# Running the per-layer-embedding and LN2 tail of one tile inside the expert loop of the next

## The diff under test

Four things are done. The tail of tile t (`fprime_steps`) becomes a generator that runs one instruction after each of the chunks 2 to 127 of the expert loop of tile t+1; the last tile's tail runs alone. Its input `r2p` stays in SBUF between tiles, its transposes are in float32, and it has a PSUM tile of its own. In the building of G, `P2g` is made in two steps, a compare on VectorE and a scaling on ScalarE; every second eviction of G goes to VectorE, and a barrier follows. In the mixer the conv LayerNorm is placed before the attention, and the two LN1 blocks are interleaved. The LayerNorm rows are loaded for every tile instead of once.

```diff
                         for tt in range(TB):
...
-                            dve("tensor_scalar", [iota_b.b, I2T.b, gT.b], [P2g[i2].b], out=P2g[i2].t[:, tt, :],
-                                in0=iota_b.t[:], scalar1=I2T.t[:, t_:t_ + 1], scalar2=gT.t[:, t_:t_ + 1],
-                                op0=ALU.is_equal, op1=ALU.mult)
+                            dve("tensor_scalar", [iota_b.b, I2T.b], [P2[i2].b], out=P2[i2].t[:, tt, :],
+                                in0=iota_b.t[:], scalar1=I2T.t[:, t_:t_ + 1], scalar2=None, op0=ALU.is_equal)
+                            act("activation", [P2[i2].b, gT.b], [P2g[i2].b], out=P2g[i2].t[:, tt, :],
+                                in_=P2[i2].t[:, tt, :], func=AF.Copy, scale=gT.t[:, t_:t_ + 1])
                         for g4 in range(TB // 4):
...
-                            act("copy", [pg.b], [gbufs[sbi]], out=G.t[:, tk + g4 * 4:tk + g4 * 4 + 4, :], in_=pg.t[:])
+                            if g4 % 2 == 0:
+                                act("copy", [pg.b], [gbufs[sbi]], out=G.t[:, tk + g4 * 4:tk + g4 * 4 + 4, :],
+                                    in_=pg.t[:])
+                            else:
+                                dve("tensor_copy", [pg.b], [gbufs[sbi]], out=G.t[:, tk + g4 * 4:tk + g4 * 4 + 4, :],
+                                    in_=pg.t[:])
...
+                    S.barrier([sem_ld, sem_dbg] + sem_lp)
...
+        def fprime_steps(mtp, st_, ps_f):
...
+            ld(pleg, pleg_s.rearrange("p (k c) -> p k c", k=8), extra=[depA], k=0)
+            ld(plep, plep_s.rearrange("p (k c) -> p k c", k=2), k=1)
+            ld(pT, pT_s.rearrange("p (k t) -> p k t", k=2)[:, :, t0p:t0p + MT], k=2)
+            ld(ln2g, ln2g_d[0:1, :].to_broadcast([128, 1024]), k=3)
+            ld(ln2b, ln2b_d[0:1, :].to_broadcast([128, 1024]), k=3)
+            yield
...
+            for b in range(2):
+                for j in range(8):
+                    tr(psf_tr[:, j, :], r2p[b].t[:, j * 128:(j + 1) * 128], ident_f.t[:], [r2p[b].b, ident_f.b],
+                       [ps_f.b])
+                    yield
+                act("copy", [ps_f.b], [r2T.b], out=r2T.t[:], in_=psf_tr)
+                yield
+                for half in range(2):
+                    for kc in range(8):
+                        mm(ps_f.t[:, half, :], r2T.t[:, kc, :], pleg.t[:, kc, half * 512:(half + 1) * 512], kc == 0,
+                           kc == 7, [r2T.b, pleg.b], [ps_f.b])
+                        yield
+                for hh in range(2):
+                    act("activation", [ps_f.b], [sg.b], out=sg.t[:, hh * 512:(hh + 1) * 512], in_=ps_f.t[:, hh, :],
+                        func=AF.Sigmoid)
+                    yield
...
+                yield from ln_steps(st_, sg.t[:], sg.b, ln2g, ln2b, o_sb.t[:], o_sb.b, f"f{b}")
+                S.dma("sp", sem_st, out_d[t0p + b * 128:t0p + (b + 1) * 128, :], o_sb.t[:], reads=[o_sb.b])
+                yield
...
+                    fstep()
                     emit_H(0)
                     for c in range(128):
                         if c + 1 < 128:
                             emit_H(c + 1)
                         emit_V(c)
-                    S.barrier([sem_ld, sem_dbg] + sem_U + sem_lp)
+                        if c >= 2:
+                            fstep()
+                    while fgen is not None:
+                        fstep()
+                    for b in range(2):
+                        dve("scalar_tensor_tensor", [x1_sb.b, bacc[2 * b], bacc[2 * b + 1]], [r2p[b].b],
+                            out=r2p[b].t[:], in0=x1_sb.t[:, b, :], scalar=ALPHA,
+                            in1=acc.t[:, 2 * b:2 * b + 2, :].rearrange("p a b -> p (a b)"), op0=ALU.mult, op1=ALU.add)
+                    S.barrier([sem_ld, sem_dbg, sem_st] + sem_U + sem_lp)
```

More of the change, by code:

```diff
@@ L267, in build @@
         clb = sbt(es, "clb", [128, 4])
[L268 to L271, removed]
         keysT = sbt(es, "keysT", [128, 16, 128], BF16)
@@ L315, in build @@
         ld(clb, clb_d[:, :])
[L316 to L319, removed]
         ld(keysT, keysT_s.rearrange("p (h n) -> p h n", h=16), extra=[depA])
@@ L367, in build, with ln_steps @@
             S.barrier([sem_ld])
-        def layer_norm(stack, r, g, b_, out_ap, out_buf, tag):
+        def ln_steps(stack, r_ap, r_b, g, b_, out_ap, out_buf, tag):
             stats = sbt(stack, "st_" + tag, [128, 2, 6])
@@ L373, in layer_norm, with run_interleaved @@
             for i in range(2):
-                dve("bn_stats", [r.b], [stats.b], out=stats.t[:, i, :], in_=r.t[:, i * 512:(i + 1) * 512])
+                dve("bn_stats", [r_b], [stats.b], out=stats.t[:, i, :], in_=r_ap[:, i * 512:(i + 1) * 512])
+                yield
             dve("bn_aggr", [stats.b], [mv.b], out=mv.t[:], in_=stats.t[:])
+            yield
             dve("tensor_scalar", [mv.b], [rstd.b], out=rstd.t[:], in0=mv.t[:, 1:2], scalar1=EPS, scalar2=None,
                 op0=ALU.add)
+            yield
             act("activation", [rstd.b], [rstd.b], out=rstd.t[:], in_=rstd.t[:], func=AF.Ln)
+            yield
             act("activation", [rstd.b], [rstd.b], out=rstd.t[:], in_=rstd.t[:], func=AF.Exp, scale=-0.5)
-            dve("tensor_scalar", [r.b, mv.b, rstd.b], [r.b], out=r.t[:], in0=r.t[:], scalar1=mv.t[:, 0:1],
+            yield
+            dve("tensor_scalar", [r_b, mv.b, rstd.b], [r_b], out=r_ap, in0=r_ap, scalar1=mv.t[:, 0:1],
                 scalar2=rstd.t[:, 0:1], op0=ALU.subtract, op1=ALU.mult)
-            dve("tensor_tensor", [r.b, g.b], [r.b], out=r.t[:], in0=r.t[:], in1=g.t[:], op=ALU.mult)
-            dve("tensor_tensor", [r.b, b_.b], [out_buf], out=out_ap, in0=r.t[:], in1=b_.t[:], op=ALU.add)
+            yield
+            dve("tensor_tensor", [r_b, g.b], [r_b], out=r_ap, in0=r_ap, in1=g.t[:], op=ALU.mult)
+            yield
+            dve("tensor_tensor", [r_b, b_.b], [out_buf], out=out_ap, in0=r_ap, in1=b_.t[:], op=ALU.add)
+            yield
+        def run_interleaved(gens):
+            gens = list(gens)
+            while gens:
+                for g_ in list(gens):
+                    try:
+                        next(g_)
+                    except StopIteration:
+                        gens.remove(g_)
+        def layer_norm(stack, r, g, b_, out_ap, out_buf, tag):
+            run_interleaved([ln_steps(stack, r.t[:], r.b, g, b_, out_ap, out_buf, tag)])
         def phase_M(mt):
@@ L398, in phase_M @@
                 ld(x_sb, x_d[t0:t0 + MT, :].rearrange("(b p) d -> p b d", p=128), k=4)
+                ln1g = sbt(pe_, "ln1g", [128, 1024])
+                ln1b = sbt(pe_, "ln1b", [128, 1024])
+                ld(ln1g, ln1g_d[0:1, :].to_broadcast([128, 1024]), k=4)
+                ld(ln1b, ln1b_d[0:1, :].to_broadcast([128, 1024]), k=4)
+                x_sb.b.w = ln1g.b.w = ln1b.b.w
                 ps_qkv = pst(pe_, "ps_qkv", [128, 2, 512])
@@ L450, in phase_M @@
                         func=AF.Identity, bias=convb.t[:, cc:cc + 1], scale=1.0)
+                for cc in range(4):
+                    mm(ps_stat.t[:, 0, :], ones_m.t[:], cacc[cc].t[:], cc == 0, cc == 3, [ones_m.b, cacc[cc].b],
+                       [ps_stat.b])
+                for cc in range(4):
+                    act("activation", [cacc[cc].b], [ysq.b], out=ysq.t[:], in_=cacc[cc].t[:], func=AF.Square)
+                    mm(ps_stat.t[:, 1, :], ones_m.t[:], ysq.t[:], cc == 0, cc == 3, [ones_m.b, ysq.b], [ps_stat.b])
+                act("copy", [ps_stat.b], [mean_sb.b], out=mean_sb.t[:], in_=ps_stat.t[:, 0, :])
+                dve("tensor_tensor", [mean_sb.b], [ysq.b], out=ysq.t[:], in0=mean_sb.t[:], in1=mean_sb.t[:], op=ALU.mult)
+                dve("scalar_tensor_tensor", [ps_stat.b, ysq.b], [rstd_c.b], out=rstd_c.t[:], in0=ps_stat.t[:, 1, :],
+                    scalar=EPS, in1=ysq.t[:], op0=ALU.add, op1=ALU.subtract)
+                act("activation", [rstd_c.b], [rstd_c.b], out=rstd_c.t[:], in_=rstd_c.t[:], func=AF.Ln)
+                act("activation", [rstd_c.b], [rstd_c.b], out=rstd_c.t[:], in_=rstd_c.t[:], func=AF.Exp, scale=-0.5)
+                for cc in range(4):
+                    dve("tensor_tensor", [cacc[cc].b, mean_sb.b], [cacc[cc].b], out=cacc[cc].t[:], in0=cacc[cc].t[:],
+                        in1=mean_sb.t[:], op=ALU.subtract)
+                    dve("tensor_tensor", [cacc[cc].b, rstd_c.b], [cacc[cc].b], out=cacc[cc].t[:], in0=cacc[cc].t[:],
+                        in1=rstd_c.t[:], op=ALU.mult)
+                    act("activation", [cacc[cc].b, clg.b, clb.b], [catT.b], out=catT.t[:, 4 + cc, :], in_=cacc[cc].t[:],
+                        func=AF.Silu, scale=clg.t[:, cc:cc + 1], bias=clb.t[:, cc:cc + 1])
                 for b in range(2):
@@ L533, in phase_M @@
                     act("copy", [ps_tr.b], [catT.b], out=catT.t[:, 0:4, b * 128:(b + 1) * 128], in_=ps_tr.t[:, 0:4, :])
[L535 to L553, removed]
@@ L554, in phase_M @@
                 if dbg is not None and mt == 0:
```

(144 more changed lines are left out.)

## What the kernel has to compute

```python
def reference(x, p, positions, ...):
    for i in range(DEPTH):
        h = x @ w_in[i]
        ...
        attn = sliding_window_attention(q, k, v, sinks[i])
        conv = conv_group(ca, cg, ...)          # GLU, causal depthwise conv(31), LayerNorm, silu
        mixed = jnp.concatenate([attn, conv], axis=-1) @ w_out[i]
        x = layer_norm(DEEPNORM_ALPHA * x + mixed, ln1_g[i], ln1_b[i])
        r = DEEPNORM_ALPHA * x + peer(x, peer_query[i], peer_keys[i], peer_u[i], peer_v[i])
        e = jax.nn.sigmoid(r @ ple_gate[i]) * (p[i] @ ple_proj[i])
        x = layer_norm(r + e, ln2_g[i], ln2_b[i])
    return x

# peer, for a token: i1, i2 from two top-16 searches; gates = softmax(best_s)
    h = jnp.einsum('cd,ced->ce', xk, u)
    act = jax.nn.gelu(h, approximate=False) * gk
    return jnp.einsum('ce,ced->cd', act, jnp.take(v_table, idk, axis=0))
```

## Baseline

| | |
|---|---|
| time, median of 3 runs | 12542.51 us (12506.71 to 12602.84) |
| the profiled execution, its own time | 12507.51 us |
| its span, slowest core | 12505.9 us |
| TensorE matmul busy | 6011.3 us (48%) |
| VectorE busy | 5770.0 us (46%) |
| ScalarE busy | 2202.7 us (18%) |
| chain of waits: PE / DVE / DMA / issue / ACT | 28% / 27% / 20% / 12% / 5% |
| HBM traffic over the span | 127 GB/s |

### Profiler output for the unedited kernel

The page is one execution under the profiler, slowest core; times in us unless marked ns, Lnnn a source line. Parts: engine busy times, 40 slices in busy tenths (PEclk is TensorE's granted clock), DMA queues, the critical chain, the costliest instruction groups (busy, mean ns, idle before and its releaser), DMA issues.

```text
span 12505.9 us, 147485 instructions; the slowest of 8 cores (12441.8 to 12505.9 us)
## 1 busy us (share of the span) xinstructions
PE 6011.3 (48%) x38336; PEld 3690.5 (30%) x38336; DVE 5770.0 (46%) x18937; ACT 2202.7 (18%) x4515; POOL 22.7 (0%) x93
## 2 busy tenths in 40 slices
PE   0012826536282654628275362836536282644627
PEld 0001414324141432314143241413324141432314
DVE  0107255372725537272543727245372735537372
ACT  0001212111111211112121111112111121211111
POOL 0000000000000000000000000000000000000000
PEclk9995958768596876859677685957768596876859
DMA  9970715325061532506153250714325071522507
GB/s 110 116 97 21 220 39 158 108 76 177 21 220 39 165 101 84 168 21 220 46 158 101 82 170 21 218 41 152 114 75 177 21 220 42 164 98 88 164 22 220
DMA packets 704146, 1422.63 MB, mean 114 GB/s; under 512 B 70672, under 2 KB 157200, under 8 KB 692368
## 3 DMA queue, kind: packets, MB, share of 16 engines
q1 hardware_dynamic: 700160, 1322.49, 33.3%
q0 software_dynamic: 3168, 90.70, 6.5%
HBM read 1486.84 MB, written 107.48 MB: 127 GB/s over the span
## 4 chain that ended last, share of the span: by engine, by line
PE 28%; DVE 27%; DMA 20%; issue 12%; another core or an unknown queue 7%; ACT 5%; DVEq 0%; SPq 0%; ACTq 0%
DMA s_Vs<-V_s 17%; PE p_acc L219 9%; PE p_ps_H L219 8%; DVE s_P L210 5%; PE p_ps_qkv L219 4%; DVE s_P2g L210 4%; DVE s_oh L210 2%; PE p_ps_qp L219 2%; DVE s_idxu L210 2%; DVE s_m L210 2%; PE p_ps_c L219 1%; DVE s_top L210 1%; DVE s_cidx L210 1%; DVE s_sc L210 1%
## 5 line engine op out<-in xcount | busy, mean ns | idle before, releaser
L210 DVE TENSOR_TENSOR s_ab<-s_hg,s_G 128x256 bf16<-128x256 f32 x2048 | 1224.6, 599 | 3153.6 <-PE p_acc L219 2914.6
L219 PE MATMUL p_ps_H<-s_x1T,s_Us 128*128 128x256 bf16 x16384 | 2165.1, 276 | 492.0 <-DMA s_Vs<-V_s 467.6
L219 PE MATMUL p_acc<-s_Vs,s_ab 128*128 128x512 bf16 x8192 | 2125.9, 382 | 34.5 <-DVE s_ab L210 31.9
L219 PEld LDWEIGHTS p_ps_H<-s_x1T,s_Us 128*128 128x128 bf16 x16384 | 1532.9, 98 | 1409.6 <-issue 1105.3
L213 ACT ACTIVATE s_hg<-p_ps_H 128x256 f32<-128x256 f32 x2048 | 785.9, 384 | 3483.6 <-PE p_ps_H L219 3364.4
L210 DVE TENSOR_SCALAR s_P2g<-s_iota_b,s_I2T,s_gT 128x128 bf16<-128x128 bf16 x4096 | 1284.6, 314 | 13.2 <-DVE s_P L210 9.1
L219 PE MATMUL p_ps_G<-s_P2g,s_P 128*128 128x128 bf16 x4096 | 558.6, 303 | 1256.5 <-DVE s_P L210 891.8
L210 DVE TENSOR_SCALAR s_P<-s_iota_b,s_I1T 128x128 bf16<-128x128 bf16 x4096 | 1017.9, 249 | 45.8 <-ACT s_gT L213 35.6
L219 PEld LDWEIGHTS p_acc<-s_Vs,s_ab 128*128 128x128 bf16 x8192 | 751.7, 98 | 653.2 <-issue 97.1
L223 PE MATMUL p_ps_t<-s_ident_f,s_IG 128*128 128x128 f32 x96 | 27.9, 429 | 1780.6 <-DVE s_IG L210 1780.6
L219 PE MATMUL p_ps_c<-s_xT,s_wc 128*128 128x256 bf16 x1024 | 189.8, 364 | 1302.5 <-DMA s_wc<-wc_s 1218.3
(11 more groups left out here) (158 smaller groups left out, 5315.1 us busy)
## 6 DMA issues: line engine op xcount, KB each, us to landing
s_Us<-U_s SPq DMA_DIRECT2D x2048, 256.0 KB, 4.1
s_Vs<-V_s SPq DMA_DIRECT2D x2048, 256.0 KB, 4.0
s_wq<-wq_s SPq DMA_DIRECT2D x64, 1024.0 KB, 11.3
U_s<-U POOLq DMA_DIRECT2D x8, 4096.0 KB, 388.8
V_s<-V POOLq DMA_DIRECT2D x8, 4096.0 KB, 700.7
s_wc<-wc_s SPq DMA_DIRECT2D x16, 2048.0 KB, 8.7
s_wout<-wout_s SPq DMA_DIRECT2D x16, 2048.0 KB, 16.4
s_pleg<-pleg_s SPq DMA_DIRECT2D x16, 2048.0 KB, 7.8
```

Source lines behind the costliest of these rows:

```text
L210: return S.op("dve", lambda: getattr(nc.vector, fn)(**kw), reads, writes)
L219: return S.op("pe", lambda: nc.tensor.matmul(out, lhsT=lhsT, rhs=rhs, start=start, stop=stop), reads, writes)
```

## Measured

The kernel now needs 22.5% more time.

The kernel became slower: 15367.59 us, median of 10 runs (15319.28 to 15477.28), beside 12552.33 us (12506.71 to 12608.83) for the kernel before; the ratio is 1.2253, 95% interval 1.2215 to 1.2291. An execution is slow, and left out of every comparison here, when one die of four cores took over 1% longer than the other at a lower granted clock, or the whole took over 1.5% longer than the kernel's fastest.

A forecast was written before the change was run, and what follows sets the result against it. Building G was taken as bound by VectorE (108 of 114 us busy), the expert loop as mostly TensorE (229 of 263). G +46, loop and tail -10, mixer -10: net +26 us a tile, about +400: 12940 us, range 12600 to 13300.

The forecast's parts named there:

- pair of compares: Building G, VectorE: the pair shrinks a little, from 0.42 to about 0.39 us.
- the last scaled one-hot: Building G: VectorE waits about 0.4 us a batch for ScalarE to finish it, besides the 3.4 us for matmuls and evictions.
- The evictions: Building G: VectorE evicts half of G and waits for its own batch, 10 us where it was 7, about +46 us a tile.
- Loop and tail: Expert loop with the previous tile's tail inside: 300 to 310 us, little free, together saving about 10 us a tile.
- Two readings of the forecast: Per-tile stage sum: one tile of 256 tokens takes about 780 us, its tail 54 us.
- The gap: Between G and the loop: barrier and 3.75 MB loaded before the first U cost perhaps 12 us more at 245 GB/s.
- The table loads: ScalarE in the expert loop: leaving Gelu and coming back costs about 16 loads a tile at 1.28 us.
- The mixer: Mixer: LayerNorms still queue on VectorE, conv LayerNorm overlaps only the QKV matmuls; saves perhaps 10 us of 50.
- The way to the other side: Loop absorbs the tail, saving 45 us; evictions stall G by only 25 us; 12060 us; chance of faster 0.18.

## Afterwards

### Why the prediction was wrong, though it had the direction

The main cause of the measured outcome is a dependency between VectorE and ScalarE that the data do not have. The change makes the scaled one-hot in two steps, a compare on VectorE and a scaling on ScalarE, and tracks the sixteen intermediate tiles of a batch as one buffer; each compare waits until ScalarE has read the tile before. The two engines take turns at 0.98 us a token where a pair of VectorE instructions took 0.42, and the building of G grows from 112.9 to 311.7 us a tile. With the tiles tracked one by one, in the same program otherwise, the kernel went from 15367.6 to 13555.6 us; with this hand-over alone put into the old kernel it went from 12563.1 to 15578.7 us.

**The step that failed.** The prediction forecast 12940 us. It said that the pair of compares "shrinks a little (0.42 to about 0.39 us)" and that ScalarE adds "about 0.4 us for the last scaled one-hot": it took the two engines for a pipeline that fills a batch and pays its lag once. The lag is paid for every token, because the write to the shared buffer waits for its reader. Both lines of the diff name that buffer, one as written, one as read, and the tracking code makes a writer wait for all readers; this was to be read without a trace. It is worth 311.7 - 193.1 = 118.6 us a tile, 1.9 ms in sixteen.

**ScalarE's pace was not asked for.** With the tiles tracked one by one, sixteen scalings still take 7.8 us against 5.8 us for the batch's compares, and G takes 193.1 us, where 171.7 us were measured with the scaled one-hot made in one VectorE instruction and the evictions shared: 21.4 us a tile that the forecast did not have. It gave ScalarE no price but the lag. The Trainium skill's page "ScalarE: Activation LUTs" (section "What ACT_TABLE_LOAD costs") prices an instruction with one per-partition operand at 186 + 93 + 0.833 ns an element; that is an estimate of 386 ns for 128 elements, and the trace has 401. The page also has neighbours overlap by 93 ns; here each starts 490 ns after the last, so they do not. The semaphore events of that trace show why: each scaling waits until ScalarE's own scaling before it has ended, since the scaled one-hots of a batch, too, are tracked as one buffer. What the scalings would take without that wait was not tried.

**The evictions.** Forecast: VectorE waits some 3.4 us a batch for evictions of its own batch, and G grows by 46 us a tile. With the scaled one-hot made in one VectorE instruction again and the evictions still shared, the kernel took 13232.7 us and G grew by 58.7 us, 3.7 us a batch. The mechanism was right and the term a little small. One reason for that can be read but was not tried alone: in the changed kernel VectorE's copy of a batch's second group of tokens starts 0.10 us after ScalarE's copy of the first has ended (5650.04 + 0.59, then 5650.73). Both write the same tracked buffer of G, so the four copies run one after the other, and the second engine brings no overlap at all. But in the changed kernel the turns come first: there, with the hand-over in place, sharing the evictions makes only 11.9 us a tile of difference (311.7 us against 299.8 with all evictions on ScalarE). The direction was thus forecast from a term that would have given it alone, as the 13232.7 us show, but that is a small part of the measured loss; the turns, which the forecast did not have, made most of it.

**Loop and tail.** Forecast: a saving of about 10 us a tile, since the loop had little free. In the changed kernel a gap of 16.8 us between the last product for G and the first with U, and 296.8 us of loop with the tail inside, replaced 318.1 us of loop and tail: 4.5 us saved. With G built as before, the traced run shows 6.4 us lost (16.6 + 307.9), but most of its loops were granted a clock of 0.80 to 0.89; over the loops granted 0.95 or more, 5 to 6 us are saved in either kernel. The tail of 46.2 us disappears, but most comes back. (Two readings of the forecast were off without bearing on its sum: a tile takes 727 us and not 780, which is a sixteenth of the whole span with the setup in it; and its 54 us for the tail hold the loop's last 7 us, since the last product with V ended at 5899 us and its row starts at 5892.) The gap is TensorE's wait behind the barrier, for the tail's weights and the first U and V. It was priced at 12 us, although the forecast's own 3.75 MB at 245 GB/s are 15 us. TensorE's timeline across that barrier in the changed kernel:

```profile
...
5885.79 0.42 PE L219 MATMUL p_ps_G<-s_P2g,s_P 128*128 128x128 bf16 x2
5904.02 2.29 PE L219 MATMUL p_ps_H<-s_x1T,s_Us 128*128 128x256 bf16 x10 [17.82 <-DMA s_Vs<-V_s]
```

The table loads also came as counted. There are 325 - 145 = 180 more, 12 for each of the 15 loops that carry a tail; these are the 16 a tile that the prediction counted, less 4 that the tail already had. One of the pairs in ScalarE's timeline of the changed kernel, a sigmoid between two Gelus:

```profile
...
5966.59 1.28 ACT L213 ACT_TABLE_LOAD   x1 [0.57 <-PE p_ps_f L219]
5967.88 0.60 ACT L213 ACTIVATE s_sgf<-p_ps_f 128x512 f32<-128x512 f32 x1
5968.50 1.28 ACT L213 ACT_TABLE_LOAD   x1
...
```

The Trainium skill says on the page "ScalarE: Activation LUTs", section "Table sets: the hidden batching unit", to group activations by table set; the trace agrees, in that each change between Gelu and Sigmoid here costs a load of 1.28 us.

**The mixer.** Forecast 10 us a tile, measured 14.0 (156.4 to 142.4).

**The way to the other side** asked that the evictions stall G by only 25 us a tile and that the loop absorb the tail for a saving of 45 us. Neither happened. With G untouched the rest of the change does make the kernel faster, 12191.4 and 12373.5 us in two runs against 12563.1 us: by some 12 to 14 us of mixer a tile, 5 to 6 us of loop and tail, and a first mixer that ends 75 us earlier (at 928 us instead of 1003). Why the first mixer ends earlier was not tested.

### What to carry to other kernels

Before one engine's loop is split over two, read the granularity at which their shared buffer is tracked: a producer that refills parts of one tracked buffer runs in lockstep with its consumer, at the full round trip for each part, and two buffers in turn do not help inside a batch. Price the second engine by its pace for the whole batch as well as by its lag. And an engine that evicts its own batch's results in program order waits for that batch's products; in the kernel before, the same evictions cost no time on ScalarE, an engine that has no other work to hold up.

### What the runs showed of the hardware

One turn between VectorE and ScalarE took 0.98 us for a 0.25 us compare and a 0.40 us scaling (128x128 bf16): some 0.33 us a turn went into the two hand-overs, about 0.16 us each way. Scalings whose inputs were ready still followed each other at 0.49 us, although one takes 0.40; each waits for ScalarE's own scaling before it, and no run took that wait away. TensorE's granted clock was 0.50, its 1.2 GHz level, in every building of G. In the expert loops behind them the mean granted clock lay between 0.79 and 1.00, and the length of G alone did not set it: it was 0.81 and 0.98 in two loops of one run behind 113 us of G, 0.95 and 0.79 in two neighbouring loops behind 171 to 172 us. The same 1592 matmuls kept TensorE busy for 247 us at 0.98 and for 292 us at 0.79.
